# Streaming encoder step on one core: the end of the expert stage rearranged (empty loop passes, last weight chunks, gathers, picks)

## What was changed

TensorE's loop takes its empty passes first, and turns the hidden rows of tile i - 1 at the start of pass i. The last tile's two down chunks are loaded into the buffers of the up chunks, and no longer wait for the down chunks of the tile before. The second gathers of the last two token groups write to buffers of their own without an addition in the transfer; VectorE adds them. The picks of the last two tiles take plain fp32 operands (one product) in place of a rounded part and a rest (two products). `x2` is added in PSUM for the last two token groups, not for the last alone.

```diff
+        last_raw = [source(f"LAST{c}", "w", *chunk_dims[4], plus=raw_at[2 + c] - cuts["w"]) for c in range(2)]
-        y_hl = [parts("mb", D, plus=t * 2 * D) for t in range(2)]
-        pick = at("mb", 2, N, plus=4 * D, mem=rounded)
+        y_last = [at("mb", D, plus=t * 2 * D) for t in range(2)]
+        pick = at("mb", 2, N, plus=4 * D)
+        second_rows = {j: at("mb", D, plus=(2 + j) * CH) for j in (JP - 2, JP - 1)}
...
-            loads((4, 5), last, sp.value_load(te_i[0:1, ds(last, 1)], min_val=0, max_val=NE - 1))
+            e_last = sp.value_load(te_i[0:1, ds(last, 1)], min_val=0, max_val=NE - 1)
+            for c in (4, 5):
+                await_step(sp, chunk_lo[c - 2], last + 1)
+                await_step(sp, chunk_in[c], last * 16)
+                chunk(c, e_last, last_raw[c - 4])
...
+                    if m and j in second_rows:
+                        await_step(pool, chunk_lo[2 + j], last)
+                        pool.indirect_dma_start(out=second_rows[j], out_offset=None, in_=y_dram, in_offset=index).then_inc(ya_in[j], 16)
+                        continue
...
-            turn_hidden(1)
             last = pe.value_load(last_i[0:1, 0:1], min_val=NE - 1, max_val=TILES - 1)
-            with pe.Fori(2, TILES) as i:
-                with pe.If(i < last):
+            skipped = TILES - last
+            tile = pe.alloc_register("tile")
+            pe.reg_mov(tile, 2)
+            with pe.Fori(2, TILES) as step:
+                with pe.If(step > skipped + 1):
+                    i = pe.snap(tile, min_val=2, max_val=TILES - 1)
+                    pe.reg_add(tile, tile, 1)
+                    turn_hidden(i - 1)
                     gate_up(i)
                     turn_rows(i + 2)
                     down(i)
-                    turn_hidden(i)
+            turn_hidden(last - 1)
             gate_up(last)
             down(last, (4,))
             turn_hidden(last)
...
                 for half in range(2):
-                    for a in range(2):
-                        last = pe.matmul(sums[u][0:n, half, :], pick[:, t, tok(j)], y_hl[t][a][:, 512 * half:512 * half + 512],
-                                         start=t + a == 0, stop=t + a == 2 and u < J - 1)
-                if t and u < J - 1:
+                    last = pe.matmul(sums[u][0:n, half, :], pick[:, t, tok(j)], y_last[t][:, 512 * half:512 * half + 512],
+                                     start=t == 0, stop=t == 1 and u < J - 2)
+                if t and u < J - 2:
                     last.then_inc(last_full, 1)
 
-            pe.wait_ge(pick_operands, 2)
-            pick_rows(0, 0)
-            pick_rows(0, 1)
-            pe.wait_ge(pick_operands, 4)
-            pick_rows(1, 0)
-            pick_rows(1, 1)
-            for u in (2, 3):
+            def own_rows(u):
+                j = ORDER[u]
+                pe.wait_ge(rows_added, u - (J - 3))
+                for half in range(2):
+                    last = pe.matmul(sums[u][:, half, :], ident, x2[:, j, half * HALF:half * HALF + HALF], start=False, stop=True)
+                last.then_inc(last_full, 1)
+
+            pe.wait_ge(pick_operands, 1)
+            pe.wait_ge(y_hi, 1)
+            for u in range(3):
+                pick_rows(0, u)
+            pe.wait_ge(y_hi, 3)
+            for u in range(3):
+                pick_rows(1, u)
+            for u in (3, 4):
+                if u == 4:
+                    pe.wait_ge(sum_ready, 1)
                 pick_rows(0, u)
                 pick_rows(1, u)
-            pe.wait_ge(sum_ready, 1)
-            pick_rows(0, J - 1)
-            pick_rows(1, J - 1)
-            j = ORDER[J - 1]
-            pe.wait_ge(ya_in[j], 32)
-            for half in range(2):
-                last = pe.matmul(MS[:, half, :], ident, x2[:, j, half * HALF:half * HALF + HALF], start=False, stop=True)
-            last.then_inc(last_full, 1)
+                own_rows(u)
...
-            def rest_of_y(t, out, cols):
...
-            for u in range(J - 1):
-                add_rows(u)
+            def add_second(j):
+                dve.wait_ge(ya_in[j], 32)
+                tt(x2[:, j, :], x2[:, j, :], second_rows[j], ALU.add).then_inc(rows_added, 1)
+
+            add_rows(0)
+            add_rows(1)
+            add_second(JP - 2)
+            add_rows(2)
+            add_second(JP - 1)
```

More of the change, by code:

```diff
@@ L430, in hawk_mlstm_hmoe_kernel @@
         weights_ready, w_split = sem("weights_ready"), sem("w_split")
-        y_hi, pick_operands = sem("y_hi"), sem("pick_operands")
+        y_hi, pick_operands, rows_added = sem("y_hi"), sem("pick_operands"), sem("rows_added")
         ya_in = [sem(f"ya_in{j}") for j in range(J)]
@@ L613, in _, with chunk @@
             head_loads(H - 1, False)
-            def chunk(c, e):
+            def chunk(c, e, into=None):
                 w, half = (w_gate, w_up, w_down)[c // 2], c % 2
@@ L621, in chunk @@
                 src = w[0, ds(e, 1), half * k * P:(half + 1) * k * P, :].rearrange("a (k p) n -> p (a k) n", p=P)
-                sp.dma_start(moe_raw[c], src).then_inc(chunk_in[c], 16)
+                sp.dma_start(moe_raw[c] if into is None else into, src).then_inc(chunk_in[c], 16)
             mix_src = (win[:, :, C_A:C_A + D], win[:, :, C_B:C_B + D], wpa, wpb)
@@ L890, in _ @@
                     n = rows_of[j]
+                    index = bass.IndirectOffsetOnAxis(ap=slot_i[0:n, m, j:j + 1], axis=0)
+                    if m and j in second_rows:
+                        await_step(pool, chunk_lo[2 + j], last)
+                        pool.indirect_dma_start(out=second_rows[j], out_offset=None, in_=y_dram, in_offset=index).then_inc(ya_in[j], 16)
+                        continue
                     if m:
                         pool.wait_ge(ya_in[j], 16)
-                    pool.indirect_dma_start(out=x2[0:n, j, :], out_offset=None, in_=y_dram,
-                                            in_offset=bass.IndirectOffsetOnAxis(ap=slot_i[0:n, m, j:j + 1], axis=0),
+                    pool.indirect_dma_start(out=x2[0:n, j, :], out_offset=None, in_=y_dram, in_offset=index,
                                             compute_op=ALU.add).then_inc(ya_in[j], 16)
@@ L1288, in _ @@
                 await_step(act, chunk_used[c - 4], last + 1)
-                act.copy(last_hl[c - 4][0], moe_raw[c]).then_inc(chunk_hi[c], 1)
+                act.copy(last_hl[c - 4][0], last_raw[c - 4]).then_inc(chunk_hi[c], 1)
             act.wait_ge(hT_full, last + 1)
@@ L1295, in _ @@
             act.wait_ge(chunk_used[5], last)
-            act.activation(y_hl[0][0], PJ[:, 2:4, :].rearrange("p a n -> p (a n)"), ACT.Copy,
+            act.activation(y_last[0], PJ[:, 2:4, :].rearrange("p a n -> p (a n)"), ACT.Copy,
                            scale=slot_w[:, ds(last - 1, 1)]).then_inc(y_hi, 1)
@@ L1299, in _ @@
                 act.wait_ge(last_full, half + 1)
-                act.activation(y_hl[1][0][:, 512 * half:512 * half + 512], PJ[:, half, :], ACT.Copy,
+                act.activation(y_last[1][:, 512 * half:512 * half + 512], PJ[:, half, :], ACT.Copy,
                                scale=slot_w[:, ds(last, 1)]).then_inc(y_hi, 1)
@@ L1305, in _ @@
                     n = rows_of[j]
-                    if u < J - 1:
+                    if u < J - 2:
                         act.wait_ge(sum_ready, u + 1)
@@ L1309, in _ @@
                     else:
-                        act.wait_ge(last_full, 2 + J)
-                        tokens = MS.rearrange("p a n -> p (a n)")
+                        act.wait_ge(last_full, 2 + u + 1)
+                        tokens = (PJ[:, 0:2], MS)[u - (J - 2)].rearrange("p a n -> p (a n)")
                     act.activation(ya[0:n, j, :], tokens, ACT.Square, accum_out=ssq[0:n, u:u + 1]).then_inc(sum_squares, 1)
@@ L2413, in low_last @@
                 dve.wait_ge(chunk_hi[c], last + 1)
-                tt(last_hl[c - 4][1], moe_raw[c], last_hl[c - 4][0].bitcast(F32), ALU.subtract).then_inc(chunk_lo[c], 1)
+                tt(last_hl[c - 4][1], last_raw[c - 4], last_hl[c - 4][0].bitcast(F32), ALU.subtract).then_inc(chunk_lo[c], 1)
             gate(last)
@@ L2460, in finish @@
                     if u < J - 1:
-                        stt(fin[0:n, j, :], fin[0:n, j, :], rstd[0:n, u:u + 1], gfin[0:n], ALU.mult, ALU.mult).then_inc(fin_ready, 1)
+                        x = fin[0:n, j, :] if u < J - 2 else PJ[:, 0:2].rearrange("p a n -> p (a n)")
+                        stt(fin[0:n, j, :], x, rstd[0:n, u:u + 1], gfin[0:n], ALU.mult, ALU.mult).then_inc(fin_ready, 1)
                         continue
```

## What the kernel has to compute

```python
x = x + merged @ w_out
x = x + _hmoe(_rmsnorm(x, g_ffn), ...)
y = _rmsnorm(x, g_final)

def _hmoe(x, ...):          # expert_id, combine: two experts of one group for each token
    out = jnp.zeros_like(t)
    for e in range(N_EXPERTS):
        hid = jax.nn.silu(t @ w_gate[e]) * (t @ w_up[e])
        out = out + combine[:, e:e + 1] * (hid @ w_down[e])
```

## Baseline

| | before |
|---|---|
| median of 3 runs | 986.64 us (986.58 to 994.72) |
| profiled execution, its own time | 987.5 us |
| span of its trace | 985.7 us |
| TensorE busy, share of the span | 96% |
| VectorE / ScalarE / GpSimd busy | 68% / 56% / 28% |
| mean granted TensorE clock | 0.996 of full speed |

### Its profile

The page is one execution under the profiler, slowest core; times in us unless marked ns, Lnnn a source line. Parts: engine busy times, 40 slices in busy tenths (PEclk is TensorE's granted clock), DMA queues, the critical chain, the costliest instruction groups (busy, mean ns, idle before and its releaser), DMA issues.

```text
span 985.7 us, 16691 instructions
## 1 busy us (share of the span) xinstructions
PE 948.5 (96%) x5934; PEld 836.5 (85%) x5934; DVE 667.4 (68%) x871; ACT 548.1 (56%) x621; POOL 273.9 (28%) x188
## 2 busy tenths in 40 slices
PE   7999999999999998999999999989899999999986
PEld 6998899889889987899999977778688888888874
DVE  6497788679769866211111123589999898998966
ACT  6647364544826554333333224558777877788753
POOL 3214334222413321434443342014111010110161
PEclk9999999999999999999999999999999999999999
DMA  9553152232314220333333288389999999999987
GB/s 269 230 165 107 25 149 64 69 107 61 93 37 133 64 86 22 96 86 85 85 87 90 92 273 327 141 282 328 412 415 413 413 414 414 415 413 414 383 213 188
DMA packets 146792, 201.07 MB, mean 204 GB/s; under 512 B 13640, under 2 KB 89822, under 8 KB 146628
## 3 DMA queue, kind: packets, MB, share of 16 engines
q1 hardware_dynamic: 138538, 173.17, 50.5%
q0 software_dynamic: 4656, 16.21, 5.5%
q10 hardware_dynamic: 3562, 11.23, 2.9%
HBM read 176.62 MB, written 23.97 MB: 203 GB/s over the span
## 4 chain that ended last, share of the span: by engine, by line
PE 75%; DVE 9%; DMA 4%; issue 4%; ACT 3%; POOL 2%; SPq 2%; DVEq 0%; POOLq 0%; ACTq 0%
PE PJ L507 63%; DVE MEM_R L2217 3%; PE NM L1505 2%; POOL MEM L893 2%; PE MS L1478 2%; PE PJ L1435 1%; DMA t_rows<-MEM 1%; PE MS L1712 1%; SPq L674 1%; DMA MEM<-expert_rows,MEM 1%; PE PJ L1357 1%; DMA RAW_VG<-in_w_in_dram 1%; DVE MEM L2048 1%; PE MS L1498 1%; DVE MEM L1944 1%
## 5 line engine op out<-in xcount | busy, mean ns | idle before, releaser
L507 PE MATMUL PJ<-MEM_R 128*128 128x272 f32 (+2 forms) x4848 | 775.8, 320 | 10.8 <-DVE MEM_R L2133 3.9
L507 PEld LDWEIGHTS PJ<-MEM_R 128*128 128x128 f32 x4848 | 694.1, 188 | 73.3 <-issue 8.5
L767 POOL TENSOR_TENSOR MEM_R<-RAW,MEM_R 128x1024 fp32r<-128x1024 f32 x75 | 186.5, 2494 | 338.6 <-ACT MEM_R L917 338.6
L2217 DVE TENSOR_TENSOR MEM_R<-CHUNK,MEM_R 128x2048 fp32r<-128x2048 f32 x100 | 224.9, 2288 | 15.6 <-ACT MEM_R L1206 14.5
L1206 ACT CAST MEM_R<-CHUNK 128x2048 fp32r<-128x2048 f32 x100 | 189.4, 1911 | 17.1 <-DMA CHUNK<-in_w_gate_dram 6.8
L917 ACT CAST MEM_R<-RAW 128x1024 fp32r<-128x1024 f32 x78 | 81.4, 1049 | 124.6 <-DMA RAW<-in_w_pb_dram 40.6
L2117 DVE TENSOR_TENSOR MERGED<-PJ,MEM 128x544 f32<-128x544 f32 x14 | 10.1, 724 | 131.9 <-PE PJ L507 131.9
L849 POOL COPY MEM<-MEM 128x1 uint32 (+1 forms) x16 | 19.7, 1233 | 228.2 <-PE MS L1712 228.2
L1944 DVE SCALAR_TENSOR_TENSOR MEM<-MEM 128x548 f32<-128x548 f32 x72 | 56.8, 790 | 9.1 <-DVE MEM L1944 1.9
L1224 ACT CAST MEM_R<-MS 128x1024 fp32r<-128x1024 f32 x17 | 17.3, 1016 | 24.1 <-PE MS L1712 24.1
L997 ACT COPY MEM<-PJ 128x272 f32<-128x272 f32 x24 | 9.0, 377 | 32.8 <-PE PJ L507 32.8
(11 more groups left out here) (353 smaller groups left out, 923.4 us busy)
## 6 DMA issues: line engine op xcount, KB each, us to landing
CHUNK<-in_w_gate_dram SPq DMA_DIRECT2D x34, 1024.0 KB, 9.8
CHUNK<-in_w_up_dram SPq DMA_DIRECT2D x34, 1024.0 KB, 10.9
CHUNK<-in_w_down_dram SPq DMA_DIRECT2D x34, 1024.0 KB, 10.0
RAW<-in_w_in_dram SPq DMA_DIRECT2D x54, 512.0 KB, 3.7
expert_rows<-MEM ACTq DMA_DIRECT2D x15, 512.0 KB, 6.0
expert_rows<-MEM SPq DMA_DIRECT2D x10, 512.0 KB
kept_rows<-MEM SPq DMA_DIRECT2D x4, 1024.0 KB
RAW<-in_w_pa_dram SPq DMA_DIRECT2D x8, 512.0 KB, 3.7
```

What stands on the lines that cost most here:

```text
L507: ins = pe.matmul(out, w(a), x(b), start=first and n == 0, stop=last and n == 2)
L767: tt(lo, raw[slot], hi.bitcast(F32), ALU.subtract).then_inc(lo_done, 1)
L2217: tt(moe_hl[c][1], moe_raw[c], moe_hl[c][0].bitcast(F32), ALU.subtract).then_inc(chunk_lo[c], 1)
```

## A guess before measuring

The gathers bound the old kernel's end; afterwards TensorE's picks and identity pairs would: last tile's products at 962.1 us + 21.8 = 983.9 us, against 977.7 us before. With the tail unchanged, about 6 us more: 992.8 us, range 985.5 to 996.5 us.

## On the chip

Change in run time: +0.7%.

| | before | after |
|---|---|---|
| median of 13 runs each | 986.57 us (985.72 to 994.72) | 996.28 us (993.52 to 999.61) |
| ratio, with its 95% interval | | 1.007 (1.0051 to 1.0089) |
| span of the profiled execution | 985.7 us | 994.6 us |
| its mean granted TensorE clock | 0.996 | 0.992 |

The changed kernel is slower: by the ratio 6.9 us (986.57 x 0.007, between 5.0 and 8.8 us), by the two medians 9.7 us.

A forecast was written before the change was run, and what follows sets the result against it.

The forecast's parts named there:

- the tail: After TensorE's last matmuls, to the span's end: 8.0 us of squares, root, scaling and stores, forecast to stay unchanged.
- the pairs with the identity: Plain fp32 matmuls with the identity on TensorE, after the last tile: two pairs, forecast at 3.8 us.
- The transfers land two to three microseconds earlier and cease to be the bound: At the kernel's end: two gathers without addition move less, so TensorE's 1.56 us wait for the last transfer no longer decides.
- The wait of pass 2 swallows the empty passes: TensorE's loop front: pass 2's 3.36 us wait for VectorE hides the moved empty passes, 2.72 us before the last tile.
- the case on top: If the empty passes are not swallowed in TensorE's loop: some 2.7 us more, near 995.5 us; no chance of its own given.

## Looking back

### Why the prediction was right, and where its steps were not

Forecast were 992.8 us, 6.2 us more, within 985.5 to 996.5 us. Measured were 996.28 us against 986.57 us as medians, and a ratio of 1.007 (1.0051 to 1.0089), which is 6.9 us. That 6.9 lies so close to 6.2 is in part luck: in the trace TensorE ended at 986.5 us and not at 983.9 us as forecast, 3.0 us of it because the last tile's products ended later than forecast, less 0.4 us for picks and pairs that were a little cheaper.

**The main cause: plain fp32 picks on TensorE at the end.** The change halves their number, 40 to 20, but each takes 0.89 us in place of 0.23 us: 17.8 us in place of 9.3 us, all behind the last tile's products and ahead of the tail. The forecast had 18 us for them and 3.8 us for the pairs with the identity; measured were 17.8 and 3.6 us. Put alone into the kernel before, these picks cost 0.81% (0.54 to 1.07%), 8.0 us, as much as the whole change within the intervals. The price could be read before the change from the one plain fp32 matmul of that size in the trace, 1.98 us for two (0.99 us each there, 0.89 us in the stream of picks). The Trainium skill, "FP8 and Floating Point Precision", section "TensorE Precision Notes", says that true fp32 takes four passes through the array; the trace agrees (0.89 us against 0.23 us for a rounded one, a factor of 3.8).

**"The transfers land two to three microseconds earlier and cease to be the bound": half wrong.** The forecast had the two gathers without an addition free TensorE of its wait for them. They did cease to decide, but only since the picks grew past them, and by 0.2 us: VectorE had added the last rows but one at 979.31 us, and TensorE came to them at 979.49 us. The plain gathers and their two additions alone, put into the kernel before, do land 2 to 3 us earlier and change nothing in the time (ratio 1.0002, 0.9977 to 1.0027). In the whole change they land later: the last ones at 979.4 us in place of 975.65 us. The step that was not seen is that the second of the early chunk loads runs beside the last store of expert rows, for which the gathers wait: the store took 6.6 to 7.0 us with the early loads and 3.0 us without. The early loads themselves did what was forecast of them, and kept TensorE fed at the last tile: without them, and with the empty passes gone from there, it waited 2.2 us. So a second bound stood just behind the first. With the old picks put back into the changed kernel it was still 0.55% (0.33 to 0.77%) slower than before, TensorE idle for 7.1 us on the gathers and then working at a mean granted clock of 0.65; with the old loads put back too, 0.18% (-0.04 to 0.40%), which cannot be told from no difference.

**"The wait of pass 2 swallows the empty passes": wrong in size.** The forecast moved 2.72 us of empty passes from the loop's end to its front, where a later wait of 3.4 us was to hide them. At the front they and the entry to the loop cost 5.2 us, and the 48 matmuls behind them took 13.1 us in place of 11.2 us: TensorE fell 7.7 us behind. The 3.4 us wait did go away, and with it the slow matmuls that had followed it, which gave back 5.4 us, so the last whole pass ended 2.3 us later. As the 2.72 us pause behind it is gone too, the last tile began 0.6 us earlier, counted from the same point ahead of the loop (263.1 us behind it in place of 263.7), and not 2.7 us. Its products ended at 965.1 us and not at 962.1 us as forecast (0.9 us of that was there before the loop began). This is near the 2.7 us that the prediction had named as the case on top. Alone in the kernel before, the new loop measured no difference (ratio 1.0001, 0.9986 to 1.0015), though its trace shows TensorE ending 2.0 us later. A candidate for why is that the kernel before sometimes pays at the other end: in one of four traces with the old loop the matmuls behind the 2.72 us pause took 16.8 us, in the other three 13.94 to 13.95 us. That was not tested.

**The parts do not add.** Alone they measured +8.0 us (picks, 5.3 to 10.6), +3.0 us (early loads, 0.6 to 5.4), and nothing for the loop and the gathers: 11 us, where the whole change measured 6.9 us (5.0 to 8.8). The intervals are too wide for that sum to show it alone; that taking the picks out of the changed kernel gave back 1.5 us by the ratios, where putting them in had cost 8.0 us, points the same way, and the traces show how. The picks and the late gathers spend the same stretch of time, from 965 to 980 us, on different engines, and only the later one counts. That is also why taking away the main cause gave back little.

Open: why the empty passes take 5.2 us at the front and 2.7 us at the end; and how much of the early loads' delay of the store reaches the end, where the times (+3.0 us, 0.6 to 5.4) and the one profile (last gather 1.1 us later) differ.

### What to carry to other kernels

Count time, not instructions, when operands go from a rounded part and a rest to plain fp32: two rounded matmuls took 0.46 us here, one plain one 0.89 us. Before a load is moved earlier, see what else is to be moved in that stretch: here a load that spared TensorE 2.2 us held back by 4 us a store that the end hung on. And where undoing the main cause gives back less than it cost, look for the next engine's wait in that run's own trace; here it was 7.1 us of TensorE waiting for gathers.

### What the runs showed of the hardware

- After idle stretches TensorE's granted clock was lower: behind the 5.2 us ahead of the loop (690.4 to 704.3 us of the changed kernel) its mean was 0.82, behind the 7.1 us wait, with the old picks put back into the changed kernel, 0.65 over the 8.5 us that followed. Such means are a part of the stretch at 1.2 GHz and a part at 2.4 GHz: in the first case 0.50 from 690.4 to 694.0 us and 1.00 from 696.0 us on, in the second 0.50 up to 986.0 us, with TensorE at work from 980.4 us. Behind the 3.36 us wait of the kernel before it was 0.50 from 705.5 to 708.0 us and 1.00 from 710.0 us on. Behind the 2.72 us pause it was 1.00 in the kernel before and 0.82 with the plain picks alone put into it, at the same place of the program.
- A 512 KB store from ScalarE's queue took 3.0 us where the next 1 MB load of SyncE's queue was issued 0.9 us behind it, and 6.6 to 7.0 us where such a load had been issued 0.9 us ahead of it. In the changed kernel the store landed at 950.9 us and that load at 952.0 us. The Trainium skill, "DMA: Bandwidth & Descriptors", section "Queues, rings and completion order", says that each transfer engine takes turns between the queues that have work for it; that the store took about twice its time and still landed ahead of the load agrees with that.
- Eight empty passes of TensorE's loop took 2.7 us at its end and, with the entry to the loop, 5.2 us at its front, within 0.05 us in every trace of either form. The Trainium skill, "Runtime: NRT & Kernel Launch", section "Instruction fetch mechanics", says that a taken branch out of the resident instructions stalls for a fetch; no run here shows whether that is the cause.
